# Gated attention's own values and state in three rounded passes, halved level distances, and another order

## The chip, the cores and the metric

The kernel runs on the 8 cores of one Trainium2 chip. Each core computes 128 of the 1024 rows of the output, with its own copy of the weights and without talking to the others. The time is the device time in microseconds of the slowest core. A core has five engines with queues of their own, each worked off in order: TensorE (PE in the profile; its weight loads are PEld), VectorE (DVE), ScalarE (ACT), GpSimd (POOL) and SyncE (SP, which here only issues the DMAs). They wait for each other by semaphores that the kernel sets by hand.

## The reference

One decoder layer in float32, x of 1024 x 1024:

```
xn   = rms_norm(h, pre_norm)
proj = xn @ W_in            # split: GLA q, k, v, low-rank gate, z;  NSA q, three k/v pairs, gates, z
o_gla = rms_norm(gla_mixer(q, k, v, log_sigmoid(a @ a_up + bias) / 16)) * silu(z)
   # S <- exp(b_last) S + (k exp(b_last - b))^T v ;  o = (q exp(b)) S + causal(q k^T decay) v
o_nsa = (g0 * compressed + g1 * selected + g2 * window attention) * silu(z)
h = h + rms_norm([o_gla, o_nsa] @ W_out, post_norm)
h = h + rms_norm((p @ W_ple) * sigmoid(h @ W_gate), ple_norm)
```

The gated linear attention (GLA) has 4 heads with keys of 64 and values of 128; the other one (NSA) has 8 query heads on 2 key heads of 64.

## The kernel before

Each core works on its last token tile ("own", slot 7 of 8) and on the seven tiles ahead of it, whose keys and values it needs. Nearly all float32 products are made exact enough by splitting both operands: ScalarE rounds a tile to the format fp32r (`..._hi`, an ACTIVATE Copy), VectorE or POOL subtracts that from the tile (`..._lo`), and TensorE adds three products, hi x hi, hi x lo and lo x hi. A few products still run in plain float32 on one matmul call each; each such call stands as two matmul records in the trace.

The stages, in TensorE's order: projections of compressed and selected keys (to about 40 us), of GLA and window keys mixed with the eight chunks of the own projections (`own_chunk`, to 118 us), the key sums of the seven tiles ahead mixed with the turning of keys (`key_sums`, `turn_keys`), then a list in one string, `PLAN` (line 508), which sets the order of everything up to the output projection. All four compute engines walk the same list, and each does its part of an item:

- `s` is the scores of one head and branch on TensorE (`scores`). In the kernel before, VectorE's masking with the maximum (`mask_max`) stands at the same word, and ScalarE's exponential one item later (`late`).
- `u` turns a 128-key piece of probabilities: POOL scales it, TensorE turns it, ScalarE rounds it (`tile_hi`), VectorE makes the low part (`tile_lo`). `v` is the product with the values, `i` the inversion of the sums on VectorE.
- `l` is one of eight distance levels of the GLA scores inside the own tile: TensorE's product, then VectorE copies the taken part (`take_level`); a level waits for the copy of the level before.
- `gla_v` is the own values (`gla_values`, lines 865 to 872: eight products of 128x512), `state` and `state_end` the two halves of the GLA state (`state_columns`, line 951: eight products of 128x256 each) from the key sums `MT`. `gla_out`, `gla_gate`, `gla_turn` make, gate and turn the GLA output, whose copy into `MIXT` the values of the second key head wait for. `hidden`, `cmp_out`, `cmp_turn` are the compression network, `m` the output projection.

The key sums lie in PSUM banks 4 to 7. `MT` is their copy times the gain, four parts on ScalarE and four on VectorE; `gla_v` waits for the first two, since it writes into bank 7. The level distances are made by VectorE from the running sums `GB` late in the stage, as b minus the b at the middle of the level's block; a second pass over all levels takes the smaller of distance and negated distance (line 1838), and ScalarE takes the exponential. Low parts of the token tiles (`x_lo`) are shared between VectorE and POOL (`POOL_X`, tiles 3 and 5). The 2 MB of w_gla_v are one DMA on SP's queue, behind that of token tile 6 and a wait for the second tile's key sums.

Of the kernel before, what the change touches and what calls it, by code (L numbers as in the profile page):

```python
# [103 lines left out]
def build_program(nc, a):  # L104
# [9 lines left out]
    POOL_X, POOL_G, DVE_G = (3, 5), (0, 2, 4, 7), (1, 3)  # L114
# [37 lines left out]
    XO = sb("own_xT", [P, KD, P], F32, RXO)  # L152
    XSQ = [sb(f"x_rows{t}", [P, DM], F32, (RT_ if t < 4 else RC) + 4096 * (t % 4)) for t in range(SLOTS)]
# [35 lines left out]
    WV = sb("w_gla_v", [P, KD, GH * GDV], F32, RWK)  # L189

# [6 lines left out]
    MT = sb("gla_key_sums", [P, KD, GK], F32, RKD)  # L197
# [12 lines left out]
    KCN = sb("cmp_keys", [64, NKV, 2, DH], F32, RWK + 42 * KB)  # L210
# [15 lines left out]
    QS = next_in([P, NH, P], F32R, "qT_hi_lo")  # L226
    NZT = next_in([P, 4, P], F32, "nsa_gate_T")
# [69 lines left out]
    VC = sm("cmp_values", [64, NKV, 2 * DH], F32R)  # L297
# [33 lines left out]
    s_wv = sem("w_gla_v_in")  # L331
# [1771 lines left out]
```

## Time and profile before

| | us |
|---|---|
| median of 3 runs (252.27 to 254.57) | 252.9 |
| profiled execution, slowest core | 252.47 |
| its span, first to last instruction (core 6) | 250.6 |
| spans of the 8 cores | 247.8 to 250.6 |

| engine | busy us of the span | share |
|---|---|---|
| TensorE | 238.9 | 95% |
| VectorE | 155.8 | 62% |
| ScalarE | 149.1 | 60% |
| POOL | 90.5 | 36% |

The span is the time between the first and the last instruction of the slowest core; 1.9 us of the device time lie around it. A matmul record lasts longer than the time until the next one can start, since the pipeline drains under its successor: costs are read from start to start. The time until a queue's next operation starts is read in the same way on the other engines.

### The profile page before, as it was taken

Reading aid. Unit: us, or ns where it says so; the run is one execution under the profiler, and the core shown is the slowest. Engines: PE = TensorE matmul, PEld = TensorE weight load, DVE = VectorE, ACT = ScalarE, POOL = GpSimd, SP = SyncE. Lnnn points to the kernel's source line nnn. Section 1 sums busy time; section 2 is a strip of 40 time slices with the busy share of each in tenths; the row PEclk is TensorE's granted clock in tenths of the full one; section 3 lists DMA queues with packets and bytes.
Section 4 is the critical chain, followed back from the end, with each engine's and each line's share of the span. In section 5 each row is a group of like instructions: output and inputs, shape, how many; then the busy total and the mean of one; then the engine's idle time right before and its main releaser. Section 6 shows DMA issues by size and latency. Waiting matters only on the chain.

```text
span 250.6 us, 3699 instructions; the slowest of 8 cores (247.8 to 250.6 us)
## 1 busy us (share of the span) xinstructions
PE 238.9 (95%) x1371; PEld 198.8 (79%) x1371; DVE 155.8 (62%) x306; ACT 149.1 (60%) x265; POOL 90.5 (36%) x88
## 2 busy tenths in 40 slices
PE   6899999999999999999999999999999979999990
PEld 4788889999988788888999948988888856644790
DVE  1545303456981998838692884768897773567343
ACT  3676476936459786544883367217766874882431
POOL 1667420694000000000233033995174793760300
PEclk9799999999999999999999999999999999999997
DMA  5999999992007327363709942097992698000002
GB/s 151 276 327 293 271 311 304 268 291 75 0 10 250 102 86 212 91 199 144 305 17 277 360 188 84 5 188 227 248 330 67 199 284 322 3 0 1 3 0 84
DMA packets 17638, 42.94 MB, mean 171 GB/s; under 512 B 1954, under 2 KB 6868, under 8 KB 17492
## 3 DMA queue, kind: packets, MB, share of 16 engines
q1 hardware_dynamic: 17476, 42.70, 55.8%
q8 instruction: 11, 0.18, 0.3%
q14 instruction: 7, 0.06, 0.1%
q10 hardware_dynamic: 144, 0.00, 0.0%
HBM read 42.17 MB, written 0.52 MB: 170 GB/s over the span
## 4 chain that ended last, share of the span: by engine, by line
PE 76%; issue 8%; ACT 5%; DVE 4%; POOL 3%; DMA 2%; DVEq 0%; POOLq 0%
PE psum L695 9%; PE psum L684 6%; PE psum L683 6%; PE psum L682 6%; PE psum L1045 4%; PE psum L703 3%; PE psum L1076 3%; PE psum L937 3%; PE psum L953 3%; PE psum L888 3%; PE psum L871 3%; PE psum L890 3%; PE psum L889 3%; PE psum L835 2%; PE psum L837 2%
## 5 line engine op out<-in xcount | busy, mean ns | idle before, releaser
L1384 ACT ACTIVATE pT_hi<-psum 128x512 fp32r<-128x512 f32 (+1 forms) x28 | 16.5, 594 | 16.0 <-PE psum L1045 15.9
L1949 DVE TENSOR_TENSOR pT_lo<-psum,pT_hi 128x512 fp32r<-128x512 f32 (+1 forms) x28 | 19.2, 690 | 9.4 <-ACT pT_hi L1384 9.2
L1502 POOL TENSOR_TENSOR gla_gate<-gla_gate,gla_gain 128x512 f32<-128x512 f32 x1 | 1.3, 1304 | 60.9 <-DVE gla_gate L1794 60.9
L682 PE MATMUL psum<-w_gla_win_hi,xT_hi 128*128 128x512 f32 (+1 forms) x64 | 22.4, 351 | 0.0
L683 PE MATMUL psum<-w_gla_win_lo,xT_hi 128*128 128x512 f32 (+1 forms) x64 | 22.4, 350 | 0.0
L684 PE MATMUL psum<-w_gla_win_hi,xT_lo 128*128 128x512 f32 (+1 forms) x64 | 22.4, 350 | 0.0
L1741 DVE TENSOR_TENSOR w_own_lo<-w_own,w_own_hi 128x792 fp32r<-128x792 f32 (+1 forms) x16 | 18.1, 1162 | 2.6 <-ACT w_own_hi L1256 2.6
L1527 POOL TENSOR_TENSOR p_slc<-p_slc,gate_over_sum 128x512 f32<-128x512 f32 x16 | 17.0, 1094 | 0.3
L1256 ACT ACTIVATE w_own_hi<-w_own 128x792 fp32r<-128x792 f32 (+1 forms) x16 | 14.8, 957 | 3.5 <-DMA w_own<-in_w_own 3.2
L888 PE MATMUL psum<-gla_k_dec_hi,x_tok_hi 128*128 128x256 f32 x56 | 16.3, 290 | 0.0
L890 PE MATMUL psum<-gla_k_dec_hi,x_tok_lo 128*128 128x256 f32 x56 | 15.8, 283 | 0.0
L889 PE MATMUL psum<-gla_k_dec_lo,x_tok_hi 128*128 128x256 f32 x56 | 15.8, 282 | 0.0
L1559 POOL TENSOR_TENSOR w_gate_lo<-w_gate,w_gate_hi 128x1024 fp32r<-128x1024 f32 x4 | 10.9, 2730 | 8.0 <-ACT w_gate_hi L1401 6.1
L683 PEld LDWEIGHTS psum<-w_gla_win_lo,xT_hi 128*128 128x128 f32 x64 | 12.1, 189 | 1.6
L1595 DVE SCALAR_TENSOR_TENSOR xT_lo<-x_raw,pre_gain,xT_hi 128x1024 fp32r<-128x1024 f32 x6 | 7.7, 1286 | 9.1 <-ACT xT_hi L1167 9.1
L682 PEld LDWEIGHTS psum<-w_gla_win_hi,xT_hi 128*128 128x128 f32 x64 | 12.1, 189 | 1.6
L684 PEld LDWEIGHTS psum<-w_gla_win_hi,xT_lo 128*128 128x128 f32 x64 | 12.1, 189 | 1.6
L1076 PE MATMUL psum<-w_out,mix_T 128*128 128x512 f32 x24 | 12.3, 595 | 0.0
L682 PE MATMUL psum<-w_slc_hi,xT_hi 128*128 128x272 f32 x42 | 12.2, 290 | 0.0
L684 PE MATMUL psum<-w_slc_hi,xT_lo 128*128 128x272 f32 x42 | 12.2, 289 | 0.0
L835 PE MATMUL psum<-w_own_hi,xT_hi 128*128 128x512 f32 (+1 forms) x32 | 12.0, 376 | 0.1
L683 PE MATMUL psum<-w_slc_lo,xT_hi 128*128 128x272 f32 x42 | 12.1, 288 | 0.0
(295 smaller groups left out, 718.2 us busy)
## 6 DMA issues: line engine op xcount, KB each, us to landing
x_rows<-in_x_tok SPq DMA_DIRECT2D x8, 512.0 KB, 8.7
w_own<-in_w_own SPq DMA_DIRECT2D x8, 512.0 KB, 4.9
w_out<-in_w_out SPq DMA_DIRECT2D x8, 512.0 KB, 7.6
w_gate<-in_ple_gate SPq DMA_DIRECT2D x8, 512.0 KB, 10.9
x_tok<-in_x_tok SPq DMA_DIRECT2D x7, 512.0 KB, 5.1
w_own<-in_w_own SPq DMA_DIRECT2D x8, 396.0 KB, 3.9
x_raw<-in_xT SPq DMA_DIRECT2D x6, 512.0 KB, 7.1
w_gla_win_raw<-in_w_gla_win SPq DMA_DIRECT2D x8, 256.0 KB, 6.4
```

What stands on the lines that cost most here:

```text
L682: pe.matmul(out, XTh[:, k, ts], wh[:, k, 0:hi], start=first, stop=False)
L683: pe.matmul(out, XTh[:, k, ts], wl[:, k, 0:hi], start=False, stop=False)
L684: return pe.matmul(out, XTl[:, k, ts], wh[:, k, 0:hi], start=False, stop=last)
L695: mm = pe.matmul(bank(2 * n + half), wc[:, k, n * P:n * P + P], x[:, k, half * 512:half * 512 + 512], start=start, stop=stop)
L835: pe.matmul(out, XTh[:, k, OWN * P:], wh[:, lo:hi], start=(k == 0), stop=False)
L888: pe.matmul(out, xh[:, cols], KDh[:, t], start=(t == 0 and dc % 2 == 0), stop=False)
L889: pe.matmul(out, xh[:, cols], KDl[:, t], start=False, stop=False)
L890: mm = pe.matmul(out, xl[:, cols], KDh[:, t], start=False, stop=(t == OWN - 1 and dc % 2 == 1))
L1076: pe.matmul(bank(half), MIXT[:, m], WO[m][:, half * 512:half * 512 + 512], start=(m == 0), stop=False)
L1527: pool.tensor_tensor(x, x, RG[:, n].unsqueeze(2).to_broadcast([P, GRP, w]), ALU.mult).then_inc(s_scl, 1)
L1741: dve.tensor_tensor(WOWNl[k % 2][:, own], WOWN[k % 2][:, own], WOWNh[k % 2][:, own].bitcast(F32), ALU.subtract).then_inc(s_ol, 1)
L1949: dve.tensor_tensor(PTl[0:w, u % PRING], bank(4 + u % 2)[0:w], PTh[0:w, u % PRING].bitcast(F32), ALU.subtract).then_inc(s_plo, 1)
```

## The change

Own values and state are made of rounded parts. ScalarE rounds own x (`XOh`) and the eight chunks of w_gla_v (`WVh`, spread over space that is free at that time), VectorE makes the low part of w_gla_v in place (`WVl`), POOL that of own x; the key sums become `MTh` (all eight on ScalarE) and `MTl` (all eight on VectorE). Eight products of the own values become 24, and 16 of the state become 48. w_gla_v comes in two loads.

The level distances are made as two halves with opposite signs, 14 operations of 128 elements in place of seven of 256 and the pass for the smaller one. They move ahead: levels 0 to 3 in front of `x_lo(0)`, levels 4 to 6 and the clearing of `ATT` in front of `x_lo(2)`.

VectorE takes the low part of token tile 5 and of the first chunk of w_cmp from POOL. POOL gives the GLA gate its gain later, between the query products and the third scaling. The compressed keys and values are handled on 128 partitions in place of 63 or 64 where they are turned and multiplied. In `PLAN`, maxima (`x`) and exponentials (`e`) become words of their own, and the order is another.

```
-    POOL_X, POOL_G, DVE_G = (3, 5), (0, 2, 4, 7), (1, 3)
+    POOL_X, POOL_G, DVE_G = (3,), (0, 2, 4, 7), (1, 3)
+    MT_ORDER = (6, 7, 4, 5, 0, 1, 2, 3)
+    V_ORDER = (4, 5, 6, 7, 0, 1, 2, 3)
...
-    PLAN = """s0 s1 gla_v s2 s3 i0 hidden level_q state cmp_out state_end u0 u1 cmp_turn z_turn u2 v0 s4 u3 v1
-        s5 l0 u4 v2 s6 l1 u5 s7 v3 l2 u6 v4 i1 i2 u7 v5 l3 s8 u8 v6 s9 l4 u9 v7 s10 l5 u10 v8 s11 l6 u11 v9 i3
-        l7 u12 v10 u13 v11 gla_out s12 s13 gla_gate u14 v12 s14 u15 v13 gla_turn s15 i4 i5 u16 v14 u17 v15 m0
-        u18 v16 m1 u19 v17 m2 u20 v18 m3 u21 v19 m4 u22 v20 m5 u23 v21 m6 u24 v22 m7 u25 v23 m8 u26 v24 m9
-        u27 v25"""
+    PLAN = """s0 x0 e0 s1 x1 e1 gla_v s2 x2 e2 s3 x3 e3 i0 hidden level_q state cmp_out state_end u0 cmp_turn u1 z_turn
+        s4 u2 l0 x4 v0 u3 v1 x5 u4 s5 v2 x6 s6 e4 e5 v3 l1 x7 u5 s7 e6 v4 l2 u6 e7 s8 i1 x8 u7 i2 v5 l3 s9
+        s10 v6 x9 u8 v7 u9 e8 s11 x10 l4 v8 u10 l5 v9 x11 l6 e9 e10 u11 v10 e11 l7 i3 u12 u13 gla_out s12
+        x12 x13 e12 s13 v11 gla_gate u14 x14 e13 u15 x15 s14 v12 s15 gla_turn v13 u16 e14 v14 v15 u17 m0
+        m1 u18 e15 v16 i4 i5 u19 v17 m2 u20 v18 m3 u21 v19 m4 u22 v20 m5 u23 v21 m6 u24 v22 m7 u25 v23 m8
+        u26 v24 m9 u27 v25"""
...
         sp.wait_ge(s_gw, SLOTS)
-        for t in range(2, OWN):
+        for t in range(2, 6):
             load_x(t)
+        sp.wait_ge(s_ownb, 4)
+        load_gla_v(1)
+        load_x(6)
         sp.wait_ge(s_m, 2)
-        sp.dma_start(WV[:], a["w_gla_v"].rearrange("k p c -> p k c")).then_inc(s_wv, 16)
+        load_gla_v(0)
...
             pe.wait_ge(s_mtd, 2)
-            pe.wait_ge(s_wv, 16)
-            pe.wait_ge(s_xog, 1)
-            for k in range(KD):
-                mm = pe.matmul(bank(SPARE), XO[:, k], WV[:, k], start=(k == 0), stop=(k == KD - 1))
+            pe.wait_ge(s_xhi, KD + 4)
+            pe.wait_ge(s_xog, 2)
+            for n, k in enumerate(V_ORDER):
+                pe.wait_ge(s_wgh, KD + n + 1)
+                pe.matmul(bank(SPARE), XOh[:, k], WVh[k][:], start=(n == 0), stop=False)
+                pe.matmul(bank(SPARE), XOl[:, k], WVh[k][:], start=False, stop=False)
+                pe.wait_ge(s_wgl, KD + n + 1)
+                mm = pe.matmul(bank(SPARE), XOh[:, k], WVl[:, k], start=False, stop=(n == KD - 1))
...
             for dc in range(KD):
-                mm = pe.matmul(bank(SPARE)[:, ct * GK:(ct + 1) * GK], MT[:, dc, ct * P:(ct + 1) * P],
-                               WV[:, dc, ct * 2 * GDV:(ct + 1) * 2 * GDV], start=(dc == 0), stop=(dc == KD - 1))
+                pe.matmul(out, MTh[:, dc, keys], WVh[dc][:, values_], start=(dc == 0), stop=False)
+                pe.matmul(out, MTh[:, dc, keys], WVl[:, dc, values_], start=False, stop=False)
+                mm = pe.matmul(out, MTl[dc][:, keys], WVh[dc][:, values_], start=False, stop=(dc == KD - 1))
...
         for n in range(len(K_STAGES)):
             keys_hi(n)
             if n + 3 < OWN:
                 x_hi(n + 3)
+            if n == 1:
+                act.wait_ge(s_xog, 1)
+                act.wait_ge(s_m, 1)
+                act.activation(XOh[:], XO[:], ACT.Copy).then_inc(s_xhi, 1)
+            elif n == 2:
+                gla_v_hi(4)
+                gla_v_hi(5)
+            elif n == 3:
+                gla_v_hi(6)
+                gla_v_hi(7)
+        gla_v_hi(0)
+        gla_v_hi(1)
         act.wait_ge(s_gtr, 1)
         act.activation(GQK[:].rearrange("p n t -> p (n t)"), bank(0), ACT.Copy).then_inc(s_gqk, 1)
+        gla_v_hi(2)
+        act.wait_ge(s_m, 4)
+        gla_v_hi(3)
+
+        act.wait_ge(s_m, OWN)
+        for dc in MT_ORDER:
+            act.activation(MTh[:, dc], bank(4 + dc // 2)[:, dc % 2 * GK:dc % 2 * GK + GK], ACT.Copy,
+                           scale=gpre[:, dc:dc + 1]).then_inc(s_mta, 1)
...
+        def level_distances(first, last):
+
+            for lev in range(first, last):
+                z = LEVELS[lev]
+                b2 = GB[:].rearrange("p c (n z) -> p (c n) z", z=z)
+                to = E[:, lev].rearrange("p (n z) -> p n z", z=z)
+                at_half = b2[:, :, z // 2 - 1:z // 2].to_broadcast([P, GK // z, z // 2])
+                dve.tensor_tensor(to[:, :, 0:z // 2], at_half, b2[:, :, 0:z // 2], ALU.subtract)
+                ins = dve.tensor_tensor(to[:, :, z // 2:], b2[:, :, z // 2:], at_half, ALU.subtract)
...
         decayed_lo(1)
+        level_distances(0, 4)
         x_lo(0)
...
+        dve.wait_ge(s_m, 1)
+        dve.memset(ATT[:], 0.0)
+        level_distances(4, NLEV).then_inc(s_lvd, 1)
         x_lo(2)
...
         keys_lo(2)
+        x_lo(5)
+        gla_v_lo(0)
         keys_lo(3)
+        gla_v_lo(1)
+        gla_v_lo(2)
+        gla_v_lo(3)
         keys_lo(4)
         x_lo(6)
...
+        for n in range(4, KD):
+            gla_v_lo(n)
+        for n, dc in enumerate(MT_ORDER):
+
+            dve.wait_ge(s_mta, n // 2 * 2 + 2)
+            dve.scalar_tensor_tensor(MTl[dc][:], bank(4 + dc // 2)[:, dc % 2 * GK:dc % 2 * GK + GK], gpre[:, dc:dc + 1],
+                                     MTh[:, dc].bitcast(F32), ALU.mult, ALU.subtract).then_inc(s_mtd, 1)
```

## Rows read from the trace of the kernel before

**Rows 1.** The page, busy time, share of the span and instructions of each engine.

```profile
PE 238.9 (95%) x1371; PEld 198.8 (79%) x1371; DVE 155.8 (62%) x306; ACT 149.1 (60%) x265; POOL 90.5 (36%) x88
```

**Rows 2.** Stretches: us, busy us of PE, PEld, DVE, ACT, POOL; clock; DMA share, GB/s.

```profile
118.00:143.00 25.00, 25.00 (x210) 24.75 (x209) 16.82 (x30) 15.77 (x18) 6.26 (x4) 1.00 0.68 229
168.00:182.00 14.00, 13.34 (x89) 11.21 (x86) 11.97 (x33) 10.00 (x26) 5.73 (x8) 1.00 0.85 218
182.00:204.00 22.00, 20.40 (x126) 17.10 (x126) 17.78 (x45) 16.67 (x44) 15.19 (x19) 1.00 0.66 212
```

**Rows 3.** The chain of waits: start us, us in the chain, engine and line.

```profile
144.68 6.87 PE psum L871 x16
...
160.52 3.46 PE psum L953 x16
...
164.57 3.65 PE psum L953 x16
```

**Rows 4.** Timeline of PE around the key sums: start us, us, what [idle before].

```profile
116.13 0.39 PE L835 MATMUL psum<-w_own_hi,xT_hi 128*128 128x512 f32 x1
...
118.00 0.39 PE L837 MATMUL psum<-w_own_hi,xT_lo 128*128 128x512 f32 x1
118.23 0.28 PE L888 MATMUL psum<-gla_k_dec_hi,x_tok_hi 128*128 128x256 f32 x1
...
123.86 0.28 PE L890 MATMUL psum<-gla_k_dec_hi,x_tok_lo 128*128 128x256 f32 x1
...
125.64 0.36 PE L888 MATMUL psum<-gla_k_dec_hi,x_tok_hi 128*128 128x256 f32 x1
```

**Rows 5.** Timeline of DVE in the same stage.

```profile
115.25 1.23 DVE L1736 TENSOR_TENSOR x_tok_lo<-x_tok,x_tok_hi 128x1024 fp32r<-128x1024 f32 x1 [0.42 <-ACT x_tok_hi L1247]
116.70 0.35 DVE L1615 SCALAR_TENSOR_TENSOR win_values<-psum,stats,win_values 128x128 fp32r<-128x128 f32 x1 [0.23 <-ACT win_values L1176]
...
119.59 1.22 DVE L1736 TENSOR_TENSOR x_tok_lo<-x_tok,x_tok_hi 128x1024 fp32r<-128x1024 f32 x1 [0.48 <-ACT x_tok_hi L1247]
...
122.43 0.74 DVE L1796 SCALAR_TENSOR_TENSOR nsa_gate<-psum,stats,nsa_gate 128x512 f32<-128x512 f32 x1
124.29 1.23 DVE L1736 TENSOR_TENSOR x_tok_lo<-x_tok,x_tok_hi 128x1024 fp32r<-128x1024 f32 x1 [1.12 <-ACT x_tok_hi L1247]
125.43 0.28 DVE L1649 TENSOR_TENSOR rot_tmp<-nsa_q,consts 128x128 f32<-128x128 f32 x1
...
126.69 0.28 DVE L1654 TENSOR_TENSOR nsa_q<-nsa_q,rot_tmp 128x128 f32<-128x128 f32 x1
...
139.30 2.43 DVE L1831 TENSOR_TENSOR gla_exponents<-gla_b 128x256 f32<-128x256 f32 x7
142.95 1.66 DVE L1836 TENSOR_SCALAR gla_key_sums<-psum,pre_gain 128x256 f32<-128x256 f32 x4 [1.22 <-PE psum L890]
```

**Rows 6.** The page, groups: count | busy us, mean ns of one | idle before.

```profile
L1384 ACT ACTIVATE pT_hi<-psum 128x512 fp32r<-128x512 f32 (+1 forms) x28 | 16.5, 594 | 16.0 <-PE psum L1045 15.9
...
L1502 POOL TENSOR_TENSOR gla_gate<-gla_gate,gla_gain 128x512 f32<-128x512 f32 x1 | 1.3, 1304 | 60.9 <-DVE gla_gate L1794 60.9
```

**Rows 7.** Timeline of ACT behind the key sums.

```profile
148.49 1.55 ACT L1325 ACTIVATE gla_key_sums<-psum,pre_gain 128x256 f32<-128x256 f32 x4
```

**Rows 8.** DMA issues: count, KB each, median us to landing.

```profile
w_gla_v<-in_w_gla_v SPq DMA_DIRECT2D x1, 2048.0 KB, 12.4
```

**Rows 9.** Timeline of POOL behind the query products.

```profile
166.35 6.03 POOL L1527 TENSOR_TENSOR p_slc<-p_slc,gate_over_sum 128x512 f32<-128x512 f32 x6
```

**Rows 10.** Timeline of PE in the attention part.

```profile
168.06 1.04 PE L1045 MATMUL psum<-consts,p_slc 128*128 128x128 f32 x8
...
181.94 0.66 PE L1045 MATMUL psum<-consts,p_win 128*128 128x128 f32 x4 [0.36 <-POOL p_win L1527]
...
190.20 1.13 PE L995 MATMUL psum<-gla_q_levels,gla_qkT 128*128 128x256 f32 x4 [0.33 <-DVE gla_att L1912]
...
201.78 0.50 PE L1063 MATMUL psum<-pT_hi,slc_values 128*128 128x512 f32 x1 [1.26 <-ACT mix_T L1371]
```

More of the change, by code:

```diff
@@ L196, in build_program @@
     XSh = [sb(f"x_tok_hi{i}", [P, DM], F32R, at_) for i, (_, at_) in enumerate(at_xs)]
-    MT = sb("gla_key_sums", [P, KD, GK], F32, RKD)
+    MTh = sb("gla_key_sums_hi", [P, KD, GK], F32R, RKD)
+    MTl = [sb(f"gla_key_sums_lo{i}", [P, GK], F32R, RWK + (34 + i if i < 6 else 37 + i) * KB) for i in range(KD)]
     GQK = sb("gla_qkT", [P, 4, P], F32, RKW)
@@ L242, in build_program @@
     MIXT = next_in([P, KD, P], F32, "mix_T")
+    WVh = [sb(f"w_gla_v_hi{k}", [P, GH * GDV], F32R, RWK + 24 * KB if k == 3 else at_nzt + 2 * KB * (3 if k == 7 else k)) for k in range(KD)]
     QE = sb("gla_q_levels", [P, NLEV + 1, GH, P], F32, at_w1)
@@ L321, in build_program @@
     s_xo = sem("own_xT_in")
-    s_xog = sem("own_xT_gained")
+    s_xog = sem("own_xT_gained_and_lo_made")
     s_gpre = sem("pre_gain_in")
     s_x_first = [sem(f"first_half_of_x_in{i}") for i in range(2)]
-    s_w_first = [sem(f"w_cmp_in{i}") for i in range(2)]
+    s_w_first = [sem(f"w_cmp_then_w_gla_v_half_in{i}") for i in range(2)]
     s_whi_first = sem("first_w_cmp_hi_made")
@@ L624, in _, with load_gla_v @@
         load_x(1)
+        def load_gla_v(half):
+            four = slice(4 * half, 4 * half + 4)
+            sp.dma_start(WV[:, four], a["w_gla_v"][four].rearrange("k p c -> p k c")).then_inc(s_w_first[half], 16)
         sp.wait_ge(s_gw, SLOTS)
-        for t in range(2, OWN):
+        for t in range(2, 6):
             load_x(t)
+        sp.wait_ge(s_ownb, 4)
+        load_gla_v(1)
+        load_x(6)
         sp.wait_ge(s_m, 2)
-        sp.dma_start(WV[:], a["w_gla_v"].rearrange("k p c -> p k c")).then_inc(s_wv, 16)
+        load_gla_v(0)
         sp.dma_start(W1[:], a["cmp_w1"]).then_inc(s_w1, 16)
@@ L1062, in values @@
             pe.wait_ge(s_plo, u + 1)
-            pe.matmul(out, v, PTh[0:w, u % PRING], start=first, stop=False)
-            pe.matmul(out, v, PTl[0:w, u % PRING], start=False, stop=last).then_inc(s_pv, 1)
+            pe.matmul(out, v, PTh[:, u % PRING], start=first, stop=False)
+            pe.matmul(out, v, PTl[:, u % PRING], start=False, stop=last).then_inc(s_pv, 1)
         def mix(piece):
@@ L1321, in _ @@
         act.activation(GB[:], GB[:], ACT.Exp, scale=1.0 / TAU).then_inc(s_eb, 1)
-        act.wait_ge(s_m, OWN)
-        for dc in range(KD // 2):
-            act.activation(MT[:, dc], bank(4 + dc // 2)[:, dc % 2 * GK:dc % 2 * GK + GK], ACT.Copy,
-                           scale=gpre[:, dc:dc + 1]).then_inc(s_mta, 1)
         def take_gla_values():
@@ L1401, in gate_hi, with exponents @@
             act.activation(PGh[k][:], PG[k][:], ACT.Copy).then_inc(s_pgh, 1)
-        late = []
-        def exponents():
-            for n in maxima(late.pop()):
+        def exponents(item):
+            for n in maxima(item):
                 exponent(n)
@@ L1413, in _ @@
         for kind, n in order:
-            if kind == "s":
-                if late:
-                    exponents()
-                late.append(n)
+            if kind == "e":
+                exponents(n)
             elif kind == "u":
                 tile_hi(n)
-                if late:
-                    exponents()
                 if n == unit0[3] + 2:
@@ L1426, in _ @@
                     gate_hi(n - len(units) + GATES_EARLY)
-            elif kind == "i" and late:
-                exponents()
             elif kind in stages:
-                if late:
-                    exponents()
                 stages[kind]()
@@ L1508, in _ @@
             x_lo(t)
+        pool.wait_ge(s_xhi, KD + 4)
+        pool.tensor_tensor(XOl[:], XO[:], XOh[:].bitcast(F32), ALU.subtract).then_inc(s_xog, 1)
         pool.wait_ge(s_lve, 1)
@@ L1592, in _ @@
                                              XTh[:, k, cols].bitcast(F32), ALU.mult, ALU.subtract).then_inc(s_xlo, 1)
+                    if k == 0 and half == 0:
+                        dve.wait_ge(s_whi_first, 1)
+                        dve.tensor_tensor(WCl[:, 0], WCr[:, 0], WCh[:, 0].bitcast(F32), ALU.subtract).then_inc(s_xlo, 1)
                 continue
@@ L1971, in _ @@
         for kind, n in order:
-            if kind == "s":
+            if kind == "x":
                 mask_max(n)
```

82 lines of the change are left out of this document (41 added, 41 removed).

## The prediction

> **What bounds the kernel now.** The page's busy shares come first: the reader is to see TensorE busy for 95% of the span and no other engine above 62% [rows 1]. TensorE's share alone proves nothing, so the table of stretches follows [rows 2]: from 118 to 143 us it works without a gap at the full granted clock of 1.00 (2.4 GHz), and between 168 and 204 us it idles 0.66 and 1.60 us. So before 168 us a microsecond of TensorE work removed shortens the run, as long as its three feeders keep up; behind 168 us the hand-overs count as well. The chain of waits says the same: the own values stand in it with 6.87 us, the two state products with 3.46 and 3.65 us [rows 3].
>
> **The change, part by part.** The sum is made against the profiled execution: 250.6 us of span, 252.47 us in all, 0.43 us under the median of 252.9.
>
> 1. *Own values in three passes.* Eight products of 128x512 in plain float32 stand as 16 records and hold the chain for 6.87 us [rows 3]. They become 24 products on rounded parts. The same shape in the last own chunk starts at 116.13, its ninth at 118.00, and the next kind at 118.23: 9 in 2.10 us, 0.233 each [rows 4]. 24 x 0.233 = 5.60, so -1.27 us.
>
> 2. *State in three passes.* 16 products of 128x256 (7.11 us together [rows 3]) become 48. The key sums have that shape: 48 from 118.23 to 123.86 + 0.12, or 0.120 each [rows 4]. 48 x 0.120 = 5.76, so -1.35 us. All of both terms lies on TensorE's gapless stretch. They would be lost only to a feeder, which is what the next steps ask.
>
> 3. *Halved level distances and ATT's clearing, moved ahead on VectorE.* Four levels, eight operations of 128 elements, now stand in front of `x_lo(0)`; three levels, six operations and the clearing stand in front of `x_lo(2)`. VectorE's queue is in order, so everything behind them moves. The trace has no such operation. The nearest are the six 128x128 ones of the query rotation: the first starts at 125.43, the sixth at 126.69, or 0.21 to 0.25 apart where each waits for nothing (two chained pairs are among them), 0.28 long [rows 5]. The lower bound is 0.21, the upper what a whole level of 256 elements takes now, 2.43 / 7 = 0.35. I take 0.21, the row with the same number of elements.
>  Eight of them are 1.7 us. `x_lo(0)` starts at 115.25 after 0.42 us of idling, so it slips by 1.26 and ends near 117.7; key sums of token tile 0 begin at 118.23 [rows 4], hidden. Behind it VectorE has work from 116.70 to 119.11 (0.48 us before `x_lo(1)` starts at 119.59), 2.4 us [rows 5]. After the change that ends near 120.0, and `x_lo(1)` at 121.25 instead of 120.8. TensorE wants it at 118.23 + 24 x 0.12 = 121.1: a stall of 0.2. The three gate operations then wait for ScalarE anyway, so the slip is gone at 122.43. Clearing 0.45 and 6 x 0.21 = 1.26 follow: `x_lo(2)` starts near 124.8 instead of 124.29 [rows 5] and ends near 126.05, where its key sums began at 125.64 [rows 4]. TensorE is then 0.45 us late in all, and that is the term: +0.45 us. With 0.35 an operation it would be 2.1.
>  In the Trainium skill, the page VectorE: DVE Perf Modes, section "The TRN2 errata — SBUF-src ops pay a fixed extra latency per instruction", speaks against the halves: the latency falls between instructions, and many small tiles pay it once each. Its formula for this operation gives an estimate of 0.29 us for 128 elements; if each of the eight held the engine that long, `x_lo(0)` would start 0.65 us later still and the term would be near 1.1.
>
> 4. *More low parts on VectorE.* `x_lo(5)` comes from POOL (1.2 us), eight `gla_v_lo` of 512 elements come new (at most 0.74, by the gate operation of that size at 122.43), and eight low parts of the key sums replace four reads (1.66 / 4 = 0.42 each). What leaves the stage's end is the two-step distance, 2.43 us and one long pass [rows 5]. VectorE is busy 16.8 of 25 us from 118 to 143 [rows 2]: 8.2 us are free, and 1.2 + 8 x 0.74 = 7.1 go in. They fit, but the last `gla_v_lo` ends only as the key sums do. ScalarE has 9.2 us free there and takes one copy of 1024 elements and eight of 512 (0.59 each by the row of that size [rows 6], so some 5.8 us). Both hide behind TensorE's 25 us; without that cover they would cost 12.9 us.
>  At the end the gate for the values is the first two low parts of the key sums: two high parts (1.55 / 4 = 0.39 each [rows 7]), then two low ones of 0.42. Against the old 2 x 0.42, that is 0.8 more. TensorE has eight score products in between (8 x 0.233), and 0.1 of stall is left: +0.1 us. All eight low parts end by 147.5 (key sums near 143.1, 8 x 0.39, 0.8); the hidden layer, which waits for them now, follows the values and two score items, near 152.5. ScalarE's eight high parts push the level exponentials and what POOL makes of them back by at most 3.1 us; on the path their first user is a level behind the first turn at 168.06 [rows 10].
>
> 5. *w_gla_v in two loads.* The 2 MB took 12.4 us with a token tile of 0.5 MB ahead of them [rows 8]. The first half is now issued behind four token tiles, at the end of the own projections (118.23); even 12.4 us later it is there, at 130.7, before ScalarE has reached it (132). SP's queue holds the load of tile 6 behind that wait, which needs the key sums of tile 2 anyway. The second half is issued near 129.5 and needs 1.5 / 2.5 of 12.4 = 7.4 us: 137, and ScalarE wants it at 138. Nothing, then; at worst 12.4 us again, 142, and ScalarE would start the high parts of the key sums 1.4 us late: 0 to +1.3.
>
> 6. *POOL.* The gain of the gate (1.30 us [rows 6]) moves between the query products and the third scaling. Those scalings start at 166.35 [rows 9]; their chain begins 1 us earlier with the exponentials of the first maxima, so they slip 0.3. TensorE's third turn comes later than that. Nothing; 1.3 if that cover is gone. At the kernel's start the first low part of w_cmp moves to VectorE: 0.35 us behind the first low half of x, hidden by two products that run on that half.
>
> 7. *The order.* Counted from start to start, TensorE loses some 3.6 us from the first turn at 168.06 to the first value product of the second half at 201.78: 0.9 among the first three turns, 0.5 before 181.94 (POOL's first window scaling), 0.5 before 190.20 (a level), 0.2 and 1.5 before 201.78 (the turned GLA output) [rows 10]. I walked the new order through the four queues with durations of these rows. (Of these the records call 0.36, 0.33 and 1.26 waiting.) Gone are the wait at 181.94, since the inversion now has a whole mask and maximum more before its turn, and nearly all of the 1.5, since four score items, two turns and two value products (4.4 us) stand between the GLA output and its turning, which takes ScalarE, POOL and VectorE about 3.8. New are 0.6 before `s4` (it waits for the compressed keys' low part), 0.35 before `s10`, 0.9 before `l5` and 0.5 around `l6` and `l7`, whose predecessors' copies stand behind a mask and maximum on VectorE. That leaves 2.6: -1.0 us, between -3.0 (all waits gone) and +1.0.
>
> Sum: -1.27 - 1.35 + 0.45 + 0.1 - 1.0 = -3.07; 252.47 - 3.07 = **249.4 us**.
>
> **Rivals.** *The order gives nothing* (VectorE works 12.0 of 14 us from 168 to 182 [rows 2] and may set the pace whatever TensorE is given): 250.4. For it speaks that row; against it that VectorE's work is unchanged in amount and starts two microseconds earlier. Chance 0.16.
> *A half costs as much as a whole* (0.35): step 3 is 2.1 instead of 0.45, 251.1. For it: a fixed part must be in 0.35 for 256 elements. Against: 0.21 on 128 elements [rows 5]. Chance 0.12. The page quoted in step 3 leans to this side.
> *VectorE and TensorE take turns*, the slower one: in the new order five maxima (`x5`, `x6`, `x7`, `x14`, `x15`) stand at the head of VectorE's queue before or just as TensorE issues their scores, partly behind a turn that needs a VectorE low part. If each made TensorE wait for one mask and maximum, 0.96 to 1.2 us, the order would cost 5.5: 252.47 - 2.07 + 5.5 = 255.9. It decides from 0.4 us at each place; from 0.9 the kernel is over 1% slower. Against it: at each place TensorE has a unit in hand whose low part is done. Chance 0.10.
> *All waits of step 7 go*: 247.4. Chance 0.06.
> The forecast keeps 0.56.
>
> **The numbers.** 1% is about what a measurement of this kernel can tell from no change: 250.4 to 255.4 is "the same". The forecast's own range is 248.4 to 250.4. Faster: its 0.54, the 0.06, and 0.07 of the first two rivals, 0.67. Slower: 0.10. The rest, 0.23, is the same. For 8 in 10 the range reaches from 247.4 to the second rival with 1 us of late loads, 252.2.
>
> **What would show it.** Right: products of the own values 0.23 apart, 5.6 us; two state stretches near 2.9; key sums of tile 2 starting 0.3 to 0.6 later against tile 0 than before; no wait of more than 0.3 us for w_gla_v's parts; less than 0.5 us before the first value product of the second half. Wrong: 128-element operations 0.3 or more apart, ScalarE waiting for a load between 130 and 143, or waits for VectorE's maxima in front of scores after 170.

## The result, and the profile after

| | before | after |
|---|---|---|
| median, us | 252.59 (251.67 to 254.57) | 249.91 (249.55 to 250.47) |
| profiled execution, slowest core, us | 252.47 | 249.91 |
| its span, us | 250.6 (core 6) | 248.1 (core 1) |
| spans of the 8 cores, us | 247.8 to 250.6 | 244.3 to 248.1 |

Times here and below leave out executions in a slower state, such as one of the change's four, 264.41 us with cores 6 and 7 at a mean granted clock of 0.90 to 0.91. The ratio of the times is 0.990 (95% interval 0.985 to 0.994); the same kernel, timed again later beside others, stands at 0.9895 (0.9855 to 0.9935). So the change is faster by 1%, 2.6 us where 3.1 were forecast.

The page's busy shares, in the form of [rows 1]:

```profile
PE 235.3 (95%) x1395; PEld 199.5 (80%) x1395; DVE 165.3 (67%) x326; ACT 156.1 (63%) x278; POOL 90.2 (36%) x87
```

TensorE works 3.6 us less, VectorE 9.5 more. The busy shares don't say where time was won or lost. Stages do, each taken on every core from the first instruction of one kind on TensorE to the first of the next:

| stage, us | before, all 8 cores | after, core 1 (slowest) | after, core 6 | forecast |
|---|---|---|---|---|
| start to first key sum | 115.5 to 118.2 | 117.35 | 116.02 | |
| key sums of tiles 0 and 1, to tile 2 | 7.4 to 7.5 (8.00 on one core) | 7.82 | 7.82 | +0.45 |
| to the own values | 18.9 | **20.76** | 18.87 | +0.1 |
| own values, to the hidden layer | 8.69 | 7.43 | 7.41 | -1.27 |
| hidden layer and state, to the first transpose | 14.85 | 13.68 | 13.67 | -1.35 |
| attention, to the first piece of the output | 35.2 | 34.38 | 33.83 | -1.0 |
| output rounds | 28.2 | 27.65 | 27.66 | 0 |
| rest | 19.1 | 19.03 | 19.02 | 0 |

The first key sum comes between 115.0 and 118.3 on all but one of the cores profiled for this study, whatever the kernel, so the first row tells nothing of the change. It matters all the same, since the forecast was added to a profile whose slowest core was late there: core 6 of the kernel before reaches the first key sum 1.7 to 2.8 us behind its seven neighbours. TensorE waited there for VectorE at 6.49 and 7.83 us (1.11 and 0.53 us), and the granted clock then stood at half, 1.2 GHz, for 3.4 us from 8.2 on. Window, busy us of PE, PEld, DVE, ACT, POOL; mean clock, DMA share, GB/s:

```profile
8.00:12.00 4.00, 4.00 (x12) 3.15 (x13) 2.29 (x4) 1.97 (x4) 3.12 (x3) 0.57 0.95 284
```

No core of the change's profile has such a stretch at that place. Of the 2.5 us between the two slowest spans, 0.9 lie in this first row and are chance.

From the first key sum on, core 6 gives 4.1 us, one more than forecast; core 1 only 1.6. The slowest core ends the run, and between these two cores the difference behind the first key sum is two waits, both in the list of TensorE's waits on core 1 (columns: line, who is waited for, total us, times, longest):

```profile
PE psum L928 <- DVE slc_kT L1861: 1.7, 1, 1.7
...
PE psum L1021 <- DVE gla_att L1964: 0.6, 1, 0.6
PE psum L1021 <- DMA gla_q_dec<-in_zeros: 0.6, 1, 0.6
PE psum L1053 <- DVE win_cmp_kT L1928: 0.5, 1, 0.5
```

TensorE's timeline on core 1 (start, us, what, idle before it), with the rows that answer to [rows 3, 4, 10]:

```profile
117.35 0.28 PE L909 MATMUL psum<-gla_k_dec_hi,x_tok_hi 128*128 128x256 f32 x1
...
125.17 0.39 PE L909 MATMUL psum<-gla_k_dec_hi,x_tok_hi 128*128 128x256 f32 x1 [0.17 <-DVE x_tok_lo L1768]
...
129.98 1.09 PE L928 MATMUL psum<-consts,nsa_q 128*128 128x128 f32 x8 [1.69 <-DVE slc_kT L1861]
...
145.93 0.50 PE L889 MATMUL psum<-w_gla_v_hi,own_xT_hi 128*128 128x512 f32 x1
...
151.55 0.39 PE L1053 MATMUL psum<-slc_kT,qT_hi_lo 128*128 128x512 f32 x1
...
160.42 0.37 PE L976 MATMUL psum<-w_gla_v_hi,gla_key_sums_hi 128*128 128x256 f32 x1
160.62 0.28 PE L977 MATMUL psum<-w_gla_v_lo,gla_key_sums_hi 128*128 128x256 f32 x1
...
163.46 0.67 PE L968 MATMUL psum<-cmp_w,cmp_hT 128*63 128x64 f32 x8
164.06 0.39 PE L976 MATMUL psum<-w_gla_v_hi,gla_key_sums_hi 128*128 128x256 f32 x1
...
167.04 0.60 PE L1067 MATMUL psum<-consts,p_slc 128*128 128x128 f32 x4
...
169.34 0.40 PE L1053 MATMUL psum<-win_cmp_kT,qT_hi_lo 128*128 128x352 f32 x1 [0.53 <-DVE win_cmp_kT L1928]
...
171.28 0.70 PE L1021 MATMUL psum<-gla_q_levels,gla_k_levels 128*128 128x128 f32 x4 [0.62 <-DMA gla_q_dec<-in_zeros]
...
187.67 0.71 PE L1021 MATMUL psum<-gla_q_levels,gla_k_levels 128*128 128x128 f32 x4 [0.62 <-DVE gla_att L1964]
```

The 24 products of the own values take 145.93 to 151.55, 5.62 us against 6.87 before [rows 3]; the state takes 3.04 and 2.98 against 7.11. Both are as costed, and what is lost stands between them and the key sums, at 129.98: the turning of the queries waits 1.69 us. VectorE's timeline there (before: [rows 5]), and POOL's (GpSimd):

```profile
125.03 0.28 DVE L1681 TENSOR_TENSOR rot_tmp<-nsa_q,consts 128x128 f32<-128x128 f32 x1
...
126.08 0.29 DVE L1685 TENSOR_TENSOR nsa_q<-nsa_q,rot_tmp 128x128 f32<-128x128 f32 x1
126.29 2.50 DVE L1686 TENSOR_TENSOR nsa_q<-nsa_q,rot_tmp 128x128 f32<-128x128 f32 x1
128.72 2.34 DVE L1861 TENSOR_TENSOR slc_kT<-psum,slc_kT 128x1024 fp32r<-128x1024 f32 x2
```

```profile
126.21 2.43 POOL L1523 TENSOR_TENSOR x_tok_lo<-x_tok,x_tok_hi 128x1024 fp32r<-128x1024 f32 x1 [5.66 <-ACT x_tok_hi L1268]
129.02 2.37 POOL L1535 TENSOR_TENSOR own_xT_lo<-own_xT,own_xT_hi 128x1024 fp32r<-128x1024 f32 x1 [0.38 <-ACT own_xT_hi L1343]
```

The last of six equal operations takes 2.50 us where its neighbours take 0.28 to 0.29. It began at 126.29; POOL's `x_lo(3)` had begun 0.08 us earlier and ended at 128.64. Everything behind it on VectorE is 2.2 us late, the first low part of the turned keys among them, and that is what the queries wait for. The `slc_kT` operations beside POOL's next pass take 1.21 each, as before the change (1.22): they have one operand in PSUM. On cores 0, 1 and 7 POOL began 0.07 to 0.08 us ahead of the last rotation operation, which took 2.49 to 2.50; on the five others 0.06 to 0.44 behind its start, and it took 0.28.

### The profile page after: what moved, and what is told of

Its sections match the earlier page's. It is cut to its first block, busy times and chain, and to the rows that moved or that the text cites. A ratio compares the mean times of both kernels' runs of the same rounds, so it can differ in the third digit from the quotient of the medians.

```text
span 248.1 us, 3783 instructions; the slowest of 8 cores (244.3 to 248.1 us)
## 1 busy us (share of the span) xinstructions
PE 235.3 (95%) x1395; PEld 199.5 (80%) x1395; DVE 165.3 (67%) x326; ACT 156.1 (63%) x278; POOL 90.2 (36%) x87
## 4 chain that ended last, share of the span: by engine, by line
PE 53%; DMA 19%; issue 8%; DVE 6%; ACT 5%; SPq 3%; POOL 2%; DVEq 0%; POOLq 0%; ACTq 0%
DMA w_slc_raw<-in_w_slc 5%; PE psum L697 5%; PE psum L699 5%; PE psum L698 5%; PE psum L1067 4%; DMA x_rows<-in_x_tok 4%; DMA w_gla_win_raw<-in_w_gla_win 4%; DMA x_raw<-in_xT 3%; PE psum L1097 3%; PE psum L958 3%; DMA gla_q_dec<-in_zeros 3%; PE psum L852 2%; PE psum L854 2%; PE psum L853 2%; POOL w_gate_lo L1588 2%
## 5 line engine op out<-in xcount | busy, mean ns | idle before, releaser
L1773 DVE TENSOR_TENSOR w_own_lo<-w_own,w_own_hi 128x792 fp32r<-128x792 f32 (+1 forms) x16 | 17.1, 1098 | 2.5 <-ACT w_own_hi L1277 2.5
L1627 DVE SCALAR_TENSOR_TENSOR xT_lo<-x_raw,pre_gain,xT_hi 128x1024 fp32r<-128x1024 f32 x6 | 8.7, 1445 | 8.6 <-ACT xT_hi L1188 8.6
```

Of the source, the lines that this page charges most:

```text
L1773: dve.tensor_tensor(WOWNl[k % 2][:, own], WOWN[k % 2][:, own], WOWNh[k % 2][:, own].bitcast(F32), ALU.subtract).then_inc(s_ol, 1)
```

## Experiments

**The halves out of the way.** The theory: an operation of VectorE with both operands in SBUF and a pass of POOL over SBUF take turns, and the one that comes second stands until the first is done.

```diff
-        dve.wait_ge(s_m, 1); dve.memset(ATT[:], 0.0)
-        level_distances(4, NLEV).then_inc(s_lvd, 1)
         x_lo(2)
 ...
         x_lo(4)
+        dve.wait_ge(s_m, 1); dve.memset(ATT[:], 0.0)
+        level_distances(4, NLEV).then_inc(s_lvd, 1)
```

> The clearing of the attention matrix and the last six half operations stand behind x_lo(4) on VectorE, so that the query rotation comes about 1.8 us earlier and is done before GpSimd begins x_lo(3). Theory (the two engines take turns): the last rotation operation takes 0.28 us on every core where it took 2.50 on cores 0, 1 and 7, TensorE's wait of 1.69 us at the turning of the queries is gone, and the stretch from the key sums of tile 2 to the own values is 18.9 to 19.1 us on all eight cores (20.75 on three of them with the change). The slowest core loses its 1.7, but core 2, which never had it, stood only 0.5 below it, so the time falls by 0.5 to 1.7, to 248.5 to 249.7. Rival (the halves cost their time wherever they stand, and the long operation is chance): the stretch stays near 20.7 on some cores and the time at 250.2. Second rival (the halves are needed early): the exponentials come late, TensorE waits in front of the first scores or the levels by over 0.5 and the time rises to 251.

Measured: 249.99 us, ratio 0.9914 (0.9884 to 0.9944). The key sums to tile 2 are back at 7.41 on five cores, so the halves do cost their 0.41; but the stretch to the own values is 21.05 on all eight, longer than with the change. My number missed and the rival's hit, for a reason that VectorE's and POOL's timelines of core 7 show:

```profile
124.54 0.28 DVE L1686 TENSOR_TENSOR nsa_q<-nsa_q,rot_tmp 128x128 f32<-128x128 f32 x1
...
128.13 1.48 DVE L1768 TENSOR_TENSOR x_tok_lo<-x_tok,x_tok_hi 128x1024 fp32r<-128x1024 f32 x1
...
130.07 1.97 DVE L1783 TENSOR_TENSOR gla_exponents<-gla_b 128x128 f32<-128x128 f32 x1
```

```profile
126.12 2.40 POOL L1523 TENSOR_TENSOR x_tok_lo<-x_tok,x_tok_hi 128x1024 fp32r<-128x1024 f32 x1 [6.08 <-ACT x_tok_hi L1268]
128.92 2.96 POOL L1535 TENSOR_TENSOR own_xT_lo<-own_xT,own_xT_hi 128x1024 fp32r<-128x1024 f32 x1 [0.40 <-ACT own_xT_hi L1343]
```

The rotation is free now (0.28), and the first half stands instead, until POOL's second pass ends at 131.88. The stall moved from one pass to the other: six halves at 0.20 cost what they cost before, and the 1.97 us come from where they were put, beside POOL's next pass.

**POOL's pass in two.** If the second comer stands for one *instruction* of the first, half an instruction costs half.

```diff
-            pool.tensor_tensor(XSl[x][:], XS[x][:], XSh[x][:].bitcast(F32), ALU.subtract).then_inc(s_xsp, 1)
+            for cols in (slice(0, DM // 2), slice(DM // 2, DM)):
+                ins = pool.tensor_tensor(XSl[x][:, cols], XS[x][:, cols], XSh[x][:, cols].bitcast(F32), ALU.subtract)
+            ins.then_inc(s_xsp, 1)
```

> GpSimd makes x_lo(3) in two instructions of 512 columns each, about 1.2 us apiece, where one of 2.43 us stood; nothing else differs. Theory (an operation of VectorE with two operands in SBUF stands for as long as one GpSimd instruction lasts): on the cores where they meet, the last rotation operation takes 1.2 to 1.5 us in place of 2.50, TensorE's wait at the turning of the queries falls from 1.69 to about 0.4 to 0.6, and the time falls by 0.5 to 1.2, to 249.0 to 249.7. Rival (the two share the memory's speed and both are merely slowed): the rotation operation and the wait keep their 2.5 and 1.7, and the time stays at 250.2.

Measured: 248.96 us, ratio 0.9867 (0.985 to 0.9885). VectorE and POOL on core 0:

```profile
124.56 1.38 DVE L1688 TENSOR_TENSOR nsa_q<-nsa_q,rot_tmp 128x128 f32<-128x128 f32 x1
125.87 2.34 DVE L1863 TENSOR_TENSOR slc_kT<-psum,slc_kT 128x1024 fp32r<-128x1024 f32 x2
128.13 2.63 DVE L1770 TENSOR_TENSOR x_tok_lo<-x_tok,x_tok_hi 128x1024 fp32r<-128x1024 f32 x1
```

```profile
124.48 2.61 POOL L1524 TENSOR_TENSOR x_tok_lo<-x_tok,x_tok_hi 128x512 fp32r<-128x512 f32 x2 [5.66 <-ACT x_tok_hi L1268]
127.29 2.40 POOL L1537 TENSOR_TENSOR own_xT_lo<-own_xT,own_xT_hi 128x1024 fp32r<-128x1024 f32 x1 [0.20 <-ACT own_xT_hi L1343]
```

1.38 us, inside what the theory gave, and the wait of the queries is 0.6. The rival falls: shared speed would not care how the pass is cut. The gain is not whole, since `x_lo(4)` now meets POOL's other pass (2.63 in place of 1.22); the stretch is 19.0 to 20.0. The profiled execution is the longest of the five (250.68 us) for another reason: on its core 0, TensorE waited 2.07 us for a load of zeros in front of `l0`, from 171.2 on its granted clock stood at half for 3.4 us, and the attention took 37.43 us in place of 33.8. The window from 170 to 180:

```profile
170.00:180.00 10.00, 9.79 (x54) 8.98 (x55) 7.25 (x22) 5.97 (x17) 1.31 (x2) 0.83 1.01 263
```

**The old order.**

```diff
-    PLAN = """s0 x0 e0 s1 x1 e1 gla_v ... state_end u0 cmp_turn u1 z_turn s4 u2 l0 x4 v0 u3 v1 x5 u4 s5 ...
+    PLAN = """s0 x0 e0 s1 x1 e1 gla_v ... state_end u0 u1 cmp_turn z_turn u2 v0 s4 x4 u3 e4 v1 s5 x5 l0 u4 ...
```

> The attention's order of work is that of the kernel before, on all engines; the three passes, the halves and the low parts stay as in the change. Theory (the order gave what the stretches show): from the first transpose of the attention to the first piece of the output 35.2 us in place of 34.0, and 0.5 more behind that, so 1.2 to 1.8 slower than the change, 251.4 to 252.0. Rival (the attention only gained because the work in front of it changed, and the order is worth nothing): 34.0 and 27.7 us for the two stretches as with the new order, 250.2. Second rival (the new order loses, as l0 now waits 0.62 for a transfer): 249.6.

Measured: 251.54 us, ratio 0.9976 (0.9946 to 1.0005), as the theory had it. The attention takes 35.2 us on all but one core (35.5), as before, and the output rounds 28.0. TensorE's waits on core 0 are the old ones:

```profile
PE psum L1085 <- ACT mix_T L1412: 1.4, 1, 1.4
...
PE psum L1068 <- POOL p_win L1554: 0.4, 1, 0.4
```

These answer to 201.78 and 181.94 in [rows 10]. So the order alone takes 1.36 us out of the attention (35.20 to 33.84) and 0.36 out of the output rounds.

**The passes undone.** Own values and state as before the change, one pass in plain f32.

```diff
-            for n, k in enumerate(V_ORDER):
-                pe.matmul(bank(SPARE), XOh[:, k], WVh[k][:], ...)   # and XOl x WVh, XOh x WVl
+            for k in range(KD):
+                mm = pe.matmul(bank(SPARE), XO[:, k], WV[:, k], start=(k == 0), stop=(k == KD - 1))
```

> Own values and state are computed in one pass of plain f32 as before the change, without high and low parts of w_gla_v, of the own rows and of the key sums; halves, order and the rest of the change stay. Theory (the passes are worth what TensorE's stretches show, and their preparation is hidden): own values 1.28 and state 1.17 us longer, nothing given back, 2.4 slower than the change: 252.6. Rival (the preparation on ScalarE, VectorE and GpSimd also cost time elsewhere, in key sums and turning): the stretch from the key sums of tile 2 to the own values is shorter by 0.5 or more on the undisturbed cores, and the time 251.5 or less.

Measured: 251.09 us, ratio 0.9959 (0.9942 to 0.9977). On all eight cores 8.69 and 14.85 us for the two stages, +1.28 and +1.17. The preparation costs TensorE little: the stretch before is 18.71 to 18.90 where it is undisturbed, for 18.87 to 19.05, so 0.16 and not the rival's 0.5. The time is 1.2 (medians) to 1.6 us (ratios) above the change, not 2.4; in the time the rival's number came out (251.5 or less), in the stretch the theory's. The median of all cores' spans, less that of the kernel before timed beside it, is -0.85 here against -3.20 for the change timed again: 2.35, the full price. That the slowest of eight cores shows less fits two things in the traces, which no run tested apart: the turn-taking stands on two cores here and on three and four in the change's profiles, and no core waits for the zeros here (33.8 to 33.9 for the attention on all cores).

**One pass of POOL, or both, to VectorE.**

```diff
-    POOL_X, POOL_G, DVE_G = (3,), (0, 2, 4, 7), (1, 3)
+    POOL_X, POOL_G, DVE_G = (), (0, 2, 4, 7), (1, 3)
         keys_lo(0)
+        x_lo(3)
         keys_lo(1)
```

> x_lo(3) is made by VectorE between the first two low parts of the turned keys, GpSimd keeps only the low part of the own rows. Theory (turn-taking with GpSimd's pass of 2.43 us is what holds the rotation): the last rotation operation takes 0.28 us on all cores, TensorE's wait at the turning of the queries is under 0.3 on all, and the stretch from the key sums of tile 2 to the own values is 18.9 to 19.3 us on every core, as VectorE pays 1.2 for a pass and gets 2.2 back. Ratio to the kernel before 0.985 to 0.989. Rival (VectorE is simply full there, and any 1.2 us more is as bad): the stretch is 20.0 or more on all cores, as when the halves were moved behind x_lo(4), and the ratio 0.990 or above.

Measured: 248.62 us, ratio 0.9868 (0.9832 to 0.9905). The rotation is 0.28 on every core and the ratio the theory's, and yet the stretch is 20.0 to 20.4, which is the rival's. Core 0, VectorE and POOL:

```profile
125.19 0.28 DVE L1686 TENSOR_TENSOR nsa_q<-nsa_q,rot_tmp 128x128 f32<-128x128 f32 x1
...
128.80 3.06 DVE L1768 TENSOR_TENSOR x_tok_lo<-x_tok,x_tok_hi 128x1024 fp32r<-128x1024 f32 x1
```

```profile
128.35 2.42 POOL L1535 TENSOR_TENSOR own_xT_lo<-own_xT,own_xT_hi 128x1024 fp32r<-128x1024 f32 x1 [8.89 <-ACT own_xT_hi L1343]
```

`x_lo(4)` came 0.44 us behind POOL's pass over the own rows and stood until that ended (130.77), then took its 1.1. Full VectorE or turn-taking? The next run tells, as it gives VectorE still more work:

```diff
-        pool.wait_ge(s_xhi, KD + 4)
-        pool.tensor_tensor(XOl[:], XO[:], XOh[:].bitcast(F32), ALU.subtract).then_inc(s_xog, 1)
 ...
         for n in range(4, KD):
             gla_v_lo(n)
+        dve.wait_ge(s_xhi, KD + 4)
+        dve.tensor_tensor(XOl[:], XO[:], XOh[:].bitcast(F32), ALU.subtract).then_inc(s_xog, 1)
```

> Both passes that GpSimd made between the gating stage and the attention (x_lo(3), low part of the own rows) are VectorE's; the second stands behind the last low part of w_gla_v, where VectorE waited 1.3 us for the key sums. Theory: no operation of VectorE with two operands in SBUF is longer than its usual duration in the stretch (0.28 for 128 elements, 1.22 for 1024), the stretch from the key sums of tile 2 to the own values is 18.9 to 19.1 on all cores, and the ratio to the kernel before 0.984 to 0.988. Rival (the added 2.4 us of VectorE come out at the end of the stretch): the low parts of the key sums start late, TensorE waits in front of the own values, and the stretch is 19.5 to 21.5.

Measured: 247.46 us, ratio 0.9823 (0.9787 to 0.986). The stretch is 18.84 to 18.87 on all eight cores; `x_lo(4)` on core 0:

```profile
128.48 1.21 DVE L1766 TENSOR_TENSOR x_tok_lo<-x_tok,x_tok_hi 128x1024 fp32r<-128x1024 f32 x1
...
140.41 1.22 DVE L1887 TENSOR_TENSOR own_xT_lo<-own_xT,own_xT_hi 128x1024 fp32r<-128x1024 f32 x1
141.80 3.22 DVE L1891 SCALAR_TENSOR_TENSOR gla_key_sums_lo<-psum,pre_gain,gla_key_sums_hi 128x256 fp32r<-128x256 f32 x8 [0.17 <-ACT gla_key_sums_hi L1360]
```

With 2.4 us more on VectorE the stretch is as short as on the change's best core (18.87), on every core: VectorE was not full, it was held. The pass over the own rows went into the time it had been waiting for the key sums (1.3 us with the change, 0.17 here).

**Three words of the order.**

```diff
-state_end u0 cmp_turn u1 z_turn s4 u2 l0 x4 v0 u3 v1 x5
+state_end cmp_turn u0 u1 z_turn s4 u2 x4 v0 u3 v1 l0 x5
-s11 x10 l4 v8
+s11 l4 x10 v8
```

> Three words of the order are moved: the turned compressed keys in front of the first transposes of probabilities, the first level product behind v1 in place of u2, and VectorE's taking of level 4 ahead of its maxima x10. The passes of GpSimd stay. Theory (three of the change's new waits are places in the order: 0.53 for the compressed keys, 0.62 to 2.1 for the zeros, 0.62 for level 4): from the first transpose to the first piece of the output 32.7 us on every core, where the change has 33.8 to 34.8; ratio to the kernel before 0.982 to 0.987. Rival (TensorE only waits elsewhere, as VectorE is the bound in these rounds): the stretch is 33.5 to 34 on most cores and the ratio near 0.989.

Measured: 248.56 us, ratio 0.986 (0.9816 to 0.9905). The attention takes 32.81 to 32.92 us on all cores, 1.0 under the change's best core, and no core waits for the zeros; the compressed keys' turning costs 0.22 ahead of it. The wait of 0.62 for a level's copy became one of 0.8 a level later, on all eight cores; the maxima `x10` and `x11` now stand in front of that copy.

**Both, and the same again beside the change.**

> Both edits together, the passes of GpSimd given to VectorE and the three moved words. If the two causes are independent, the stretches are 18.9 to 19.1 and 32.7 us on all cores, and the time lies 1.2 to 3 us below the change: ratio to the kernel before 0.977 to 0.984, near 247. If what one edit gives back is taken by the other, as VectorE is behind both, the ratio is that of the better one alone, 0.984 to 0.987.

Measured: 247.16 us, ratio 0.9801 (0.9756 to 0.9846), the stretches 18.86 to 19.3 and 32.8 to 33.4: in the stretches the two causes add. The profiled execution is the longest of the four (250.46 us): its core 1 reaches the first key sum only at 120.63, behind 3.4 us at half the granted clock from 52.2 on.

> The change once more, beside the versions that are to beat it. Theory: it stands 0.987 to 0.992 of the kernel before, and the rotation's last operation is long on some cores and short on others, as VectorE's and GpSimd's arrival differ by less than a microsecond. Rival: the long operation was chance in one execution, and no core shows it now.

> GpSimd's two passes given to VectorE, the order as in the change. Theory: 0.982 to 0.986 of the kernel before and 1.2 to 2 us below the change beside it. Rival (the ratio of the first look was luck of its four runs): within 1 us of the change.

> The same and the three moved words of the order. Theory: 0.7 to 1.5 us below the version without the moved words, as the first transposes to the first piece of the output take 32.85 us in place of 33.84 and the stretch before it 0.22 more. Rival (what the moved words give is within the spread of the slowest core): the same time as without them.

Measured side by side: the change 249.31 us (ratio 0.9895), without POOL's passes 248.49 (0.9858; 0.9824 to 0.9892), with the moved words too 247.46 (0.9814; 0.9779 to 0.9849). The first edit gives 0.8 us by medians and 0.9 by ratios, so the rival's "within 1 us" held and not the 1.2 to 2 expected; its interval overlaps the change's, and what shows it is the stretch, 18.84 to 18.88 on all cores. The second gives 1.0 to 1.1, as expected. The version with both beats both kernels: 4.5 us under the kernel before it, 1.9 under the change. The change shows the long operation on cores 0, 5, 6 and 7 this time, each with POOL 0.08 us ahead. VectorE and then POOL on core 0, and both on core 1:

```profile
124.49 2.49 DVE L1686 TENSOR_TENSOR nsa_q<-nsa_q,rot_tmp 128x128 f32<-128x128 f32 x1
...
124.41 2.41 POOL L1523 TENSOR_TENSOR x_tok_lo<-x_tok,x_tok_hi 128x1024 fp32r<-128x1024 f32 x1 [5.66 <-ACT x_tok_hi L1268]
```

```profile
124.94 0.28 DVE L1686 TENSOR_TENSOR nsa_q<-nsa_q,rot_tmp 128x128 f32<-128x128 f32 x1
...
127.41 1.22 DVE L1768 TENSOR_TENSOR x_tok_lo<-x_tok,x_tok_hi 128x1024 fp32r<-128x1024 f32 x1
...
125.08 2.42 POOL L1523 TENSOR_TENSOR x_tok_lo<-x_tok,x_tok_hi 128x1024 fp32r<-128x1024 f32 x1 [5.88 <-ACT x_tok_hi L1268]
127.88 3.02 POOL L1535 TENSOR_TENSOR own_xT_lo<-own_xT,own_xT_hi 128x1024 fp32r<-128x1024 f32 x1 [0.38 <-ACT own_xT_hi L1343]
```

On core 0 POOL began 0.08 us before the rotation's last operation, on core 1 0.14 behind it: the price of those 0.2 us is 2.2. On core 1 it is POOL that came second to `x_lo(4)` and took 3.02 us instead of 2.4.

**One more move**, level 5 ahead of the tenth transpose and level 6 ahead of the maxima:

```diff
-x10 v8 u10 l5 v9 x11 l6
+x10 v8 l5 u10 v9 l6 x11
```

> Level 5's product is moved ahead of u10 and VectorE's taking of it ahead of u10's low part, and level 6's ahead of the maxima x11, so that TensorE does not wait 0.84 us for level 5 to be taken. Theory: the stretch from the first transposes to the first piece of the output falls from 32.85 to 32.1 to 32.4 us on every core, the time by 0.4 to 0.8. Rival (VectorE's work in these rounds is the bound, and the wait only moves on to level 7, to the exponentials of item 11 or to the values): 32.8 or more.

Measured: 247.53 us, ratio 0.9824 (0.9792 to 0.9857), the same time as without it; the attention takes 33.2 to 33.3 us (33.55 on one core), 0.4 longer. The rival held in its number and in that the wait only moved, to a place it had not named: TensorE now waits 0.8 us in front of a transpose for a low part of VectorE's.

## Why the prediction was right and where it missed

The time lies in the range, and that is partly luck. A core without the two waits gives 4.1 us from the first key sum on, not 3.1: the order and the output rounds gave 0.9 more than forecast. The stall that the prediction did not see takes 1.9 back on the core that ends the run, and a load 0.55 more. Of 4.1 us that leaves 1.6 on the slowest core, and 0.9 that the first row gives by chance make the 2.5 us between the two profiles.

- *Step 1*: 5.62 us measured, 5.60 forecast. *Step 2*: right mechanism, 0.26 too good: 6.02 instead of 5.76, since three of the 48 products, the first of each half (160.42 to 160.62) and the last of the first half, take 0.20 to 0.22 and not 0.120.
- *Step 3*: the halves cost what was taken: 0.20 apart, +0.41 us at the key sums of tile 2 for 0.45 (all of it in front of tile 2; the 0.2 forecast in front of tile 1 is not there). On four cores tile 2 comes at 7.99, near the 8.00 of one core before, with tile 1 already 0.5 late on all five. The Trainium skill's page VectorE: DVE Perf Modes, section "The TRN2 errata — SBUF-src ops pay a fixed extra latency per instruction", had given 0.29 as an estimate; the recorded duration, 0.28, agrees with it, but the next operation starts 0.20 behind, and that decides. **What failed is the end of this step**: I followed the slip to the key sums and stopped, and did not ask what is late next. It is the query rotation, whose last operation stands in [rows 5] at 126.69 and ends at 126.97. In the trace of the kernel before POOL's pass begins right behind it, and `x_lo(4)` already takes 0.2 too long at that pass's end (POOL, then VectorE):

```profile
127.10 2.40 POOL L1494 TENSOR_TENSOR x_tok_lo<-x_tok,x_tok_hi 128x1024 fp32r<-128x1024 f32 x1 [3.04 <-ACT x_tok_hi L1247]
...
129.16 1.43 DVE L1736 TENSOR_TENSOR x_tok_lo<-x_tok,x_tok_hi 128x1024 fp32r<-128x1024 f32 x1
```

  What counts is which of the two begins first. Before, the operation began 0.41 us ahead of POOL (126.69 against 127.10), and I had VectorE 0.5 later there. That is what happened: counted from the first key sum, the operation moved from 8.46 to 8.94 us, while POOL's pass stayed at 8.87 (8.86 with the change). On the four cores with tile 1 late, POOL's pass is late too (9.45), and the operation at 9.01 stays ahead of it. Cost: 1.9 us on three or four of eight cores, and so on the slowest. No rival named it.
- *Step 6* counted what POOL does, not what its passes hold up; its other half was right, nothing was lost through the gain of the gate.
- *Step 4*: the first own product starts 0.39 us behind the last score product (145.54 to 145.93) where the others are 0.23 apart, so 0.16 for the 0.1 forecast. *Step 5*: on three of eight cores ScalarE waits 0.24, 0.29 and 0.43 us for the second half of w_gla_v, near 137, where I had it just in time. That was among the signs of being wrong; it cost TensorE nothing, as the stretch is 19.04 to 19.05 on these cores and 19.04 on core 3, which has no such wait.
- *Step 7*: -1.0 forecast, -1.36 on a core without the wait for the zeros, -0.8 on core 1, -0.4 on core 2. Its terms as listed do not give its 2.6: 3.6 less 0.5 and 1.5 leaves 1.6, and the new waits add 2.35. It holds only if the 0.9 among the first turns and the 0.5 before 190.20 go as well, which the text does not say; TensorE's list of waits with the change has neither. The new waits in front of `s4` (0.53 for 0.6) and `l5` (0.62 for 0.9) are there; those before `s10`, `l6` and `l7` are not, and the wait before the first value product of the second half is gone as forecast. What was missing is a transfer: `l0` was moved ahead, and four loads of zeros stand in front of it. In the chain of waits on core 1:

```profile
160.70 0.67 SPq L660
161.41 0.65 SPq L662
162.10 1.95 SPq L660
164.09 6.94 DMA gla_q_dec<-in_zeros
171.28 0.70 PE psum L1021 x4
```

They are issued one after the other from the end of the hidden layer on (160.70), and the last lands at 171.03. I had costed the exponentials' way to `l0` and not its DMA. In other profiled executions the wait was up to 2.1 us; with `l0` behind `v1` it is on no core in one run and at most 0.7 us, on one or two cores, in three others.
- The output rounds gave 0.55 us that I had at nothing. The old order gives back 0.36 of it. The other 0.2 stands at the products with the compressed values, which the change made 128 partitions high in place of 64 (`64x512` in the trace before): from the output piece in front of them to the first embedding product TensorE takes 2.58 us before (221.64 to 224.22 on core 6) and 2.18 with the change and with the old order; 0.2 of these 0.4 go into a longer wait behind it (0.31 for 0.11). No run undid that part alone.

## What to carry to other kernels

When an edit shifts an engine's queue by even a microsecond, follow the shift past the first wait that absorbs it, and lay the other engine's long passes beside what now stands there: here a small operation next to a 2.4 us pass of POOL over SBUF lost what was left of that pass or nothing. It can pay to give an engine in the critical hand-over more work rather than let a slower one work beside it, if the work fits its waits. For an item that is moved ahead, list every load behind its semaphores with its landing time, and compare stages on all cores, since the slowest one alone mixes several causes.

## What the hardware showed that was not expected

VectorE and POOL take turns at SBUF by whole instructions: 2.50 us for an operation of 0.28 beside a pass of 2.43, 1.38 beside one instruction of half the size, 3.06 for `x_lo(4)` beside 2.42, none of it for operations with one operand in PSUM, and in the other direction 3.02 us for a POOL pass of 2.4. The Trainium skill's page SBUF — State Buffer, section "Who interferes with whom", states such a rule: a VectorE instruction with two SBUF inputs contends with a GpSimd instruction that reads SBUF, one with at most one such input, outside the 2-port modes, does not, and the order of issue decides which of the two blocks. The traces here agree, with the numbers above and 1.21 us each for the `slc_kT` operations beside POOL's pass, 1.22 without POOL.

TensorE's granted clock stood at half for 3.4 us on single cores, each time soon after TensorE had waited: 1.11 and 0.53 us at the start of core 6 of the kernel before, and 2.07 us for the zeros on one core of the split pass, where the attention took 1.5 us more than that wait.
